# A transformer stack on eight cores: the first network's down projection as Strassen products, with weight sums made by adding transfers

## The chip, the cores and the metric

The kernel runs on 8 cores of one Trainium2 chip, as one program on every core with data of its own. A core has TensorE (PE in the rows: matmuls from on-chip memory into 8 banks of PSUM), VectorE (DVE), ScalarE (ACT), GpSimd (POOL) and SyncE (SP), which issues most transfers. The metric is the device time in microseconds of the slowest core.

## The reference

The reference runs a small model with two layers on a prompt of 512 tokens (with 16 meta tokens ahead of it) and on a second sequence of 64 new tokens. Cut to what matters here:

```
for l in range(2):
    h = h + 0.5 * swiglu(rms_norm(h, norm_ffn1[l]), ffn1_wg[l], ffn1_wu[l], ffn1_wd[l])
    u = rms_norm(h, norm_mix[l])
    h = h + (ab_mixer(u) if l % 2 == 0 else pool_mixer(u))
    h = h + 0.5 * swiglu(rms_norm(h, norm_ffn2[l]), ffn2_wg[l], ffn2_wu[l], ffn2_wd[l])

swiglu(x, wg, wu, wd) = (silu(x @ wg) * (x @ wu)) @ wd
```

The width of the model is 1024, that of the hidden layer 2816, and all is float32. The change touches the first swiglu of layer 0 and above all its product with `wd`, 2816 x 1024.

## The kernel before, in words

Seven cores take a share of the prompt each, the eighth the second sequence. In the first network a core computes 528 token columns (`SLOTS`, two halves of 264 called `HALF`), since the mixer needs keys and states of earlier tokens; after the mixer it goes on with 90 (`WIN`). Layer 0's first network is laid out with features on partitions: 8 chunks of 128 rows for the model (`DC`), 22 for the hidden layer (`FC`).

**Two parts of each number.** A float32 is split into a high and a low part of a rounded type. ScalarE makes the high part of a weight unit (`high_part`, L576), VectorE the low part as the difference (`low_part`, L450; a few on GpSimd). A product is high x high, high x low of the data, and low x high: three matmuls for each pair of weight block and column half (`unit`, `columns` with L1583). `w_high` and `w_low` hold two units (three of a smaller size in the pairs), so `high_part(n)` waits until the high matmuls of unit n - 2 are through (`high_used`) and its low part is made; `low_part(n)` waits for unit n - 2 (`unit_used`).

**Up projection.** The first 6 of the 22 chunks are computed plainly. The other 16 go as 8 pairs through Strassen's algorithm in Winograd's form: seven products of blocks (`block_product`, L1672) in the place of eight. Three of a pair's four weight sums are VectorE's (`s2`, `s3`, `s4`, L1032), the fourth is an adding transfer from memory onto the loaded block, issued by GpSimd when `s3` is done (L1499). VectorE adds the products up (`bank_sum`, L1102), ScalarE takes silu, VectorE multiplies (`hidden_1`, L1055), ScalarE makes `hid_high` (L638) and VectorE `hid_low` (L1059). The order on every engine is written out by hand as one list for each engine, and an engine that waits holds up all that stands behind it in its list. The load of a later block waits for the low part that frees its buffer (`load_of_pair`, L487).

**Down projection.** 16 units of 11 x 128 weight columns (`DN1_W` = 1408): chunk c of the output takes units 2c and 2c + 1, one for each half of the 22 hidden chunks, into two banks (both column halves), 66 matmuls a unit. When a chunk is done VectorE adds half of it to `resid` (L1166), ScalarE makes `x_high` and a square, VectorE `x_low`, GpSimd sums the squares (L1507); these feed the projections of the mixer (from unit `U_AF`), whose first unit takes the chunks in order as they come. SyncE loads the 704 KB units through three buffers (`raw3`). In the midst ScalarE and VectorE compute a few values of 4 columns for the mixer's lower bounds (`lower_bounds`).

## Time and profile before

| What | Value |
|---|---|
| Time, median of 3 runs | 850.87 us (848.41 to 850.97) |
| Time of the profiled execution | 847.9 us |
| Its span, first to last instruction, slowest core | 846.1 us |
| TensorE busy | 809.1 us, 96% |
| VectorE busy | 619.7 us, 73% |
| ScalarE busy | 486.8 us, 58% |
| GpSimd busy | 61.8 us, 7% |
| Moved | 171.76 MB, 203 GB/s on average |

The span of a core runs from its first to its last instruction; the time of the execution holds 1.8 us more around it. A busy share is an average over stages whose limits differ, so it says little about what one stage is worth. Rows name an operation by its line in the kernel, its engine, what it writes and what it reads, partitions x elements, and a count.

### The profile page before, as it was taken

The numbers are of one execution on the slowest core, as the hardware profiler recorded it, in microseconds if no ns is written. First come the engines' busy times: TensorE is split into PE (matmuls) and PEld (weight loads), VectorE is DVE, ScalarE is ACT, GpSimd is POOL, SyncE is SP. The second block draws the span as 40 slices with busy tenths as digits, with TensorE's granted clock in tenths as the row PEclk, the third lists the DMA queues.
The fourth block names the chain that finished last, engine by engine and source line by source line (L and its number), as shares of the span: only waits on it lengthen the run. The fifth ranks groups of instructions, "written<-read, shape, count | busy, mean of one in ns | idle before, by whom it ended". The sixth has DMA issues, their size and how long they took to land.

```text
span 846.1 us, 12685 instructions; the slowest of 8 cores (837.7 to 846.1 us)
## 1 busy us (share of the span) xinstructions
PE 809.1 (96%) x5194; PEld 687.3 (81%) x5194; DVE 619.7 (73%) x711; ACT 486.8 (58%) x546; POOL 61.8 (7%) x46
## 2 busy tenths in 40 slices
PE   7999999999999999999999888899999999899995
PEld 7999999999999999999878766666666666566663
DVE  4787988889893334325688966888878888679884
ACT  5534444444453322224978764877877777487772
POOL 0000000000000001001006521100020000200000
PEclk9999999999999999999999989999999999899998
DMA  8333344444445222216634716999999999999970
GB/s 254 113 139 76 101 127 123 125 125 127 112 149 181 75 98 100 87 52 237 215 108 174 236 50 218 334 342 349 349 325 338 347 344 336 335 347 346 336 274 14
DMA packets 28013, 171.76 MB, mean 203 GB/s; under 512 B 3885, under 2 KB 4781, under 8 KB 10676
## 3 DMA queue, kind: packets, MB, share of 16 engines
q1 hardware_dynamic: 26228, 165.71, 57.0%
q0 software_dynamic: 1152, 4.19, 3.1%
q10 hardware_dynamic: 576, 1.05, 0.5%
q8 instruction: 41, 0.67, 0.3%
q14 instruction: 16, 0.13, 0.1%
HBM read 169.56 MB, written 1.39 MB: 202 GB/s over the span
## 4 chain that ended last, share of the span: by engine, by line
PE 74%; DMA 8%; DVE 7%; issue 4%; ACT 3%; POOL 2%; DVEq 0%; SPq 0%; ACTq 0%; POOLq 0%
PE ps L1583 26%; PE ps L1602 25%; PE ps L1672 10%; PE ps L1893 8%; DMA raw<-in_w_up 7%; DVE w_low L450 3%; ACT w_high L576 2%; DMA resid<-in_x 1%; POOL w_low L450 1%; DVE scratch L1102 1%; DVE w_kept L1032 1%; PE ps L1969 1%; DVE raw L1032 1%; DVE bank_kept L1102 1%; PE ps L1921 1%
## 5 line engine op out<-in xcount | busy, mean ns | idle before, releaser
L576 ACT ACTIVATE w_high<-raw 128x1024 fp32r<-128x1024 f32 (+4 forms) x100 | 145.0, 1458 | 117.0 <-PE ps L1583 56.3
L450 DVE TENSOR_TENSOR w_low<-raw,w_high 128x1024 fp32r<-128x1024 f32 (+4 forms) x95 | 161.8, 1706 | 44.1 <-PE ps L1583 33.7
L450 DVE TENSOR_TENSOR w_low<-raw_more,w_high 128x2048 fp32r<-128x2048 f32 x76 | 173.2, 2283 | 11.1 <-ACT w_high L576 10.9
L576 ACT ACTIVATE w_high<-raw_more 128x2048 fp32r<-128x2048 f32 x78 | 149.6, 1919 | 54.8 <-PE ps L1602 19.3
L1602 PE MATMUL ps<-w_high,tok_high 128*90 128x512 f32 x264 | 106.2, 402 | 0.7 <-DVE tok_low L1438 0.7
L1602 PE MATMUL ps<-w_high,tok_low 128*90 128x512 f32 x264 | 104.4, 395 | 0.0
L1602 PE MATMUL ps<-w_low,tok_high 128*90 128x512 f32 x264 | 72.2, 395 | 2.9 <-DVE w_low L450 2.9
L1583 PE MATMUL ps<-hid_low,w_high 128*128 128x264 f32 x352 | 71.4, 284 | 0.0
L1583 PE MATMUL ps<-hid_high,w_high 128*128 128x264 f32 x352 | 71.3, 284 | 0.0
L1672 PE MATMUL ps<-b_x,w_high 128*128 128x264 f32 x512 | 67.3, 284 | 0.0
L1672 PEld LDWEIGHTS ps<-b_x,w_high 128*128 128x128 f32 x512 | 64.2, 188 | 0.0
L1602 PEld LDWEIGHTS ps<-w_low,tok_high 128*90 128x90 f32 x264 | 41.0, 157 | 23.9 <-DVE w_low L450 4.5
L1602 PEld LDWEIGHTS ps<-w_high,tok_high 128*90 128x90 f32 x264 | 41.4, 157 | 19.7 <-issue 1.0
L1583 PE MATMUL ps<-x_high,w_high 128*128 128x264 f32 x256 | 52.4, 286 | 4.8 <-DVE x_low L977 3.8
L1602 PEld LDWEIGHTS ps<-w_high,tok_low 128*90 128x90 f32 x264 | 41.2, 156 | 17.8
L1583 PEld LDWEIGHTS ps<-hid_low,w_high 128*128 128x128 f32 x352 | 54.6, 188 | 0.0
L1583 PEld LDWEIGHTS ps<-hid_high,w_high 128*128 128x128 f32 x352 | 54.3, 188 | 0.0
L1893 PE MATMUL ps<-w_high,hid_t_high 128*90 128x512 f32 x132 | 52.2, 395 | 0.2
L1583 PE MATMUL ps<-x_low,w_high 128*128 128x264 f32 x256 | 52.0, 284 | 0.0
L1893 PE MATMUL ps<-w_high,hid_t_low 128*90 128x512 f32 x132 | 51.8, 392 | 0.0
L634 ACT ACTIVATE scratch<-scratch 128x528 f32<-128x528 f32 x22 | 14.2, 646 | 58.4 <-DVE scratch L1102 47.2
L1583 PE MATMUL ps<-hid_high,w_low 128*128 128x264 f32 x352 | 45.5, 285 | 0.0
(295 smaller groups left out, 1404.6 us busy)
## 6 DMA issues: line engine op xcount, KB each, us to landing
raw_more<-in_w_up SPq DMA_DIRECT2D x52, 1024.0 KB, 32.4
raw<-in_w_up SPq DMA_DIRECT2D x35, 1024.0 KB, 7.0
raw_more<-in_w_dn SPq DMA_DIRECT2D x26, 1024.0 KB, 26.7
raw<-in_w_dn SPq DMA_DIRECT2D x16, 704.0 KB, 4.0
raw<-in_w_dn SPq DMA_DIRECT2D x7, 1024.0 KB, 27.2
resid<-in_x SPq DMA_DIRECT2D x8, 528.0 KB, 9.6
raw<-in_w_up POOLq DMA_DIRECT2D x8, 512.0 KB, 5.6
raw<-in_w_out SPq DMA_DIRECT2D x4, 1024.0 KB, 5.7
```

Source lines behind the costliest of these rows:

```text
L450: ops.tensor_tensor(share(w_low, n), raw(n), share(w_high, n), ALU.subtract) \
L576: a.activation(share(w_high, n), raw(n), ACT.Copy).then_inc(high_done, 1)
L634: a.activation(work[:, 0], work[:, 0], ACT.Silu).then_inc(s["silu_done"], 1)
L1032: v.tensor_tensor(out, a, b, op).then_inc(s["w_summed"], 1)
L1102: v.tensor_tensor(out, kept, pair(product_bank(i, p)), ALU.add).then_inc(s["post_done"], 1)
L1583: ins = mm(ps[:, bank + half, 0:HALF], w[:, m, k], x[:, k_of + k, half * HALF:(half + 1) * HALF], start=(first and k == 0 and i == 0), sto ...
L1602: ins = mm(ps[0:n, bank, 0:w.shape[2]], x[:, k_of + k], w[:, k], start=(first and k == 0 and i == 0), stop=(last and k == w.shape[1] - 1))
L1672: ins = mm(ps[:, product_bank(i, p) + m, 0:HALF], w[:, m, k], b_parts[p][:, j, k], start=(first and k == 0 and j == 0), stop=(last and k = ...
L1893: ins = mm(ps[0:WIN, bank + b, :], x[:, 2 * i + k], w[:, k, b], start=(first and k == 0 and j == 0), stop=(last and k == 1))
L1921: last = transpose(ps[:, 4 + j % 2, i * WIN:(i + 1) * WIN], hid_tok[0:WIN, j % 2, i * P:(i + 1) * P], ident[0:WIN, 0:WIN])
L1969: last = mm(ps[0:WIN, g // 2, g % 2 * 256:(g % 2 + 1) * 256], pooled_t[:, 2 * g + k], w_pool[:, g, k], start=(k == 0), stop=(k == 1))
```

## The change

The 2816 x 1024 matrix is cut into 4 column pairs q of 256 outputs, each with four blocks A11, A12, A21, A22 of 11 x 128 x 128 weights, and the hidden layer into even and odd chunks and left and right column halves. Seven products D2, D1, D5, D6, D3, D7, D4, each over the four q, replace the eight block products: 28 units of 11 weight blocks on one column half, 33 matmuls a unit, into one bank each. The products run in the outer loop, q in the inner.

Weights: D2, D1 and D4 use blocks as loaded. D5 uses A21 + A22, made by an adding transfer of A22 onto the loaded A21 (`x_spare[q]`). For D6 ScalarE negates `x_spare[q]` in place and GpSimd adds A11 by another transfer; for D3 a third adds A12. D7's sum is VectorE's (`third_sum`). Features: VectorE makes four sums per chunk pair in the up projection (`hidden_sums`) and one more in D1 (`h_sum`); the high and low parts of a product's features are made one product ahead (`h_high_part` on ScalarE, `h_low_part` on VectorE), those of D2 and D1 in the up projection by ScalarE and GpSimd (`first_high_parts`, `first_low_parts`), where `hidden_high_1` and `hidden_low_1` go. VectorE adds each product into `resid` (`post`), some by way of `u_down`; even chunks are complete with D3, odd ones with D4. GpSimd sums the squares after its transfers. The lower bounds move to units 9 to 11, and several semaphores are merged.

```diff
-U_AF = U_DN1 + 2 * DC
+D2, D1, D5, D6, D3, D7, D4 = range(PRODUCTS)
+A11, A12, A21, A22 = range(4)
+DOWN_UNITS = PRODUCTS * DOWN_PAIRS
...
+DOWN_ORDER = [2 * q for q in range(DOWN_PAIRS)] + [2 * q + 1 for q in range(DOWN_PAIRS)]
+POSTS_OF = {D2: 1, D1: 1, D5: 1, D6: 2, D3: 1, D7: 2, D4: 1}
+K_PARTS = slice(0, 6), slice(6, KF)
...
+            hid = sb("hid", [P, FC, SLOTS], F32, fifth)
+            h_parts = sb("h_parts", [P, 2, 2, KF, HALF], F32R, fifth)
...
+        h_of = {D2: h21, D1: h11, D5: h11, D6: h11, D3: h22, D7: h12, D4: h21}
+        ring = [raw3[:, 0, 0:DN1_W], tok_spare[:], raw3[:, 1, 0:DN1_W], raw3[:, 2, 0:DN1_W]]
...
+        def added(engine, turn, q):
+            done, earlier = ("s1_odd_in", 0) if q % 2 else ("s1_in", PAIRS)
+            engine.wait_ge(s[done], 16 * (earlier + 2 * turn + q // 2 + 1))
...
+            def load_ring(q, block):
+                sync.dma_start(ring[q], d["w_dn1"][4 * q + block]).then_inc(ring_in[q][0], 16)
+            def load_spare(k, q):
+                sync.dma_start(x_spare[:, k], d["w_dn1"][4 * q + A21]).then_inc(x_spare_in[k], 16)
...
+            for q in range(DOWN_PAIRS):
+                wait_low(sync, down(D2, q))
+                load_ring(q, A11)
+                if q == 0:
+                    sync.wait_ge(unit_used, U_DN1)
+                load_spare(q, q)
+            for q in range(2):
+                load_spare(4 + q, q)
+            for q in range(2, DOWN_PAIRS):
+                sync.wait_ge(s["down_summed"], q - 1)
+                load_spare(4 + q % 2, q)
+            for q in range(DOWN_PAIRS):
+                wait_low(sync, down(D7, q))
+                load_ring(q, A22)
...
+            def first_high_parts(p, ks, count):
                 act.wait_ge(s["hid_done"], count)
-                a.activation(hid_high[:, f], work[:, 1], ACT.Copy).then_inc(s["hid_high_done"], 1)
+                a.activation(h_parts[:, p, 0, ks], h_of[p][:, ks], ACT.Copy).then_inc(s["h_high"], 1)
...
+                    k = PLAIN // 2 + i - 1
+                    first_high_parts(D1, slice(k, k + 1), PLAIN + 2 * i)
...
+                k = PLAIN // 2 + i
+                first_high_parts(D2, slice(k, k + 1), PLAIN + 2 * i + 1)
+                if i == 1:
+                    for p in (D2, D1):
+                        first_high_parts(p, slice(0, PLAIN // 2), PLAIN)
...
+            def down_high_part(p, q):
+                if p in (D5, D6, D3):
+                    added(act, p - D5, q)
+                elif p == D7:
+                    act.wait_ge(s["down_summed"], q + 1)
+                else:
+                    ring_landed(act, p, q)
+                high_part(down(p, q))
+            def h_high_part(p, part):
+                act.wait_ge(unit_used, down(p - 1, 0))
+                if p != D3:
+                    act.wait_ge(s["h_summed"], UP_SUMS + (part + 1 if p == D6 else 0))
+                a.activation(h_parts[:, p % 2, 0, K_PARTS[part]], h_of[p][:, K_PARTS[part]], ACT.Copy) \
+                    .then_inc(s["h_high"], 1)
+            def x_part(pos):
+                c = DOWN_ORDER[pos]
+                x_ready(act, pos)
+                x_high_part(1, c)
+                square(pos, c)
+            down_high_part(D2, 1)
+            for j in range(DOWN_UNITS):
+                if j + 2 < DOWN_UNITS:
+                    down_high_part(*divmod(j + 2, DOWN_PAIRS))
+                else:
+                    high_part(U_DN1 + j + 2)
+                p, q = divmod(j, DOWN_PAIRS)
+                if q == DOWN_PAIRS - 1 and p + 2 < PRODUCTS:
+                    h_high_part(p + 2, 0)
+                if q == 0 and D2 < p < D4:
+                    h_high_part(p + 1, 1)
+                if p == D1:
+                    act.wait_ge(unit_used, down(p, q) + 1)
+                    a.activation(u_down(q), ps[:, j % 8, 0:HALF], ACT.Copy).then_inc(s["down_copied"], 1)
+                if 9 <= j < 13:
+                    wait_low(act, down(D5, j - 9))
+                    a.activation(x_spare[:, j - 9], x_spare[:, j - 9], ACT.Copy, scale=-1.0).then_inc(s["down_copied"], 1)
+                if j == LB_TURN:
                     act.wait_ge(s["lb_exp_done"], 1)
                     a.activation(lb_e, lb_e, ACT.Exp).then_inc(s["lb_exp_done"], 1)
+                if j == LB_TURN + 1:
                     act.wait_ge(s["lb_done"], 1)
                     a.activation(ln_free, lb, ACT.Ln, scale=-1.0, bias=ones[:, 0:1])
                     a.activation(ln_lb, lb_e, ACT.Ln).then_inc(s["ln_done"], 1)
-                if (n - U_DN1) % 2:
-                    c = (n - U_DN1) // 2
-                    x_high_part(1, c)
-                    square(1, c)
+                if p == D3 and q in (1, 2):
+                    x_part(q - 1)
+                if p == D7 and q in (1, 2):
+                    x_part(q + 1)
+                if p == D4:
+                    x_part(DOWN_PAIRS + q)
...
+            def h_sum(out, x, y, ks, after=0):
+                if after:
+                    dve.wait_ge(s["h_summed"], after)
+                h_sums[0] += 1
+                v.tensor_tensor(out[:, ks], x[:, ks], y[:, ks], ALU.subtract).then_inc(s["h_summed"], 1)
+            def hidden_sums(ks, lows):
+                dve.wait_ge(s["h_low"], lows)
+                earlier = h_sums[0]
+                h_sum(h11, h12, h11, ks)
+                h_sum(h21, h22, h21, ks)
+                h_sum(h12, h22, h12, ks, earlier + 1)
+                h_sum(h21, h21, h11, ks, earlier + 2)
...
+                if i == 2:
+                    hidden_sums(slice(0, PLAIN // 2), 5)
...
-                hidden_low_1(PLAIN + 2 * i + 1, PLAIN + 2 * i + 1)
+                if i:
+                    k = PLAIN // 2 + i - 1
+                    hidden_sums(slice(k, k + 1), 2 * i + 2 - (i == 1) * 2)
...
+            def add_to(out, x, factor):
+                v.scalar_tensor_tensor(out, x, factor, out, ALU.mult, ALU.add).then_inc(s["down_posted"], 1)
+            def post(p, q):
+                if p > D2:
+                    dve.wait_ge(s["down_posted"], posts_until(p - 1, q))
+                out = ps[:, (p * DOWN_PAIRS + q) % 8, 0:HALF]
+                two = ps[:, (p * DOWN_PAIRS + q) % 8:(p * DOWN_PAIRS + q) % 8 + 1, 0:HALF].to_broadcast([P, 2, HALF])
+                left, right = slice(0, HALF), slice(HALF, SLOTS)
+                even, odd = resid[:, 2 * q], resid[:, 2 * q + 1]
+                if p == D1:
+                    dve.wait_ge(s["down_copied"], q + 1)
+                if p in (D2, D1):
+                    add_to(even[:, left], out, 0.5)
+                if p == D5:
+                    add_to(resid[:, 2 * q:2 * q + 2, right], two, 0.5)
+                if p == D6:
+                    dve.wait_ge(s["down_copied"], q + 1)
+                if p in (D6, D7):
+                    v.tensor_tensor(u_down(q), u_down(q), out, ALU.subtract if p == D6 else ALU.add).then_inc(s["down_posted"], 1)
+                    dve.wait_ge(s["down_posted"], posts_until(p, q) - 1)
+                if p == D6:
+                    add_to(even[:, right], u_down(q), 0.5)
+                if p == D7:
+                    add_to(split(odd), u_down(q).rearrange("p (o n) -> p o n", o=1).to_broadcast([P, 2, HALF]), 0.5)
+                if p == D3:
+                    add_to(even[:, right], out, 0.5)
+                if p == D4:
+                    add_to(odd[:, left], out, -0.5)
+            def third_sum(q):
+                dve.wait_ge(x_spare_in[4 + q % 2], 16 * (q // 2 + 1))
+                wait_low(dve, down(D1, q))
+                v.tensor_tensor(ring[q], ring[q], x_spare[:, 4 + q % 2], ALU.subtract).then_inc(s["down_summed"], 1)
+            def h_low_part(p, part):
+                ks = K_PARTS[part]
+                dve.wait_ge(s["h_high"], FIRST_LOWS + 2 * (p - D5) + part + 1)
+                v.tensor_tensor(h_parts[:, p % 2, 1, ks], h_of[p][:, ks], h_parts[:, p % 2, 0, ks], ALU.subtract) \
+                    .then_inc(s["h_low"], 1)
+            hidden_sums(slice(KF - 1, KF), FIRST_LOWS)
+            for j in range(DOWN_UNITS):
+                p, q = divmod(j, DOWN_PAIRS)
+                dve.wait_ge(unit_used, down(p, q) + 1)
+                if p == D2:
+                    dve.wait_ge(resid_in[q], 32)
+                if j == DOWN_UNITS - 1:
+                    post(p, q)
+                    x_low_part(1, DOWN_ORDER[-1])
+                low_part(dve, v, U_DN1 + j + 2)
+                if j < DOWN_UNITS - 1:
+                    post(p, q)
+                if q < 2 and D1 <= p < D4:
+                    h_low_part(p + 1, q)
+                if p == D1 and q >= 2:
+                    if q == 2:
+                        dve.wait_ge(s["h_low"], FIRST_LOWS + 2)
+                    h_sum(h11, h22, h11, K_PARTS[q - 2])
+                if p in (D6, D3) and q >= 2:
+                    third_sum(2 * (p - D6) + q - 2)
+                if j == LB_TURN:
+                    bounds_difference()
+                if j == LB_TURN + 1:
+                    bounds()
...
+                if p == D7 and q:
+                    x_low_part(1, DOWN_ORDER[q - 1])
+                if p == D4 and q == 0:
+                    x_low_part(1, DOWN_ORDER[3])
+                if p == D4 and q < DOWN_PAIRS - 1:
+                    x_low_part(1, DOWN_ORDER[DOWN_PAIRS + q])
...
+            first_lows = [0]
+            def first_low_parts(p, ks):
+                first_lows[0] += 1
+                pool.wait_ge(s["h_high"], first_lows[0])
+                g.tensor_tensor(h_parts[:, p, 1, ks], h_of[p][:, ks], h_parts[:, p, 0, ks], ALU.subtract) \
+                    .then_inc(s["h_low"], 1)
+            add_second_block(0)
+            for i in range(PAIRS):
+                k = PLAIN // 2 + i
+                if i:
+                    first_low_parts(D1, slice(k - 1, k))
+                if i < PAIRS - 1:
+                    add_second_block(i + 1)
+                first_low_parts(D2, slice(k, k + 1))
+                if i == 1:
+                    for p in (D2, D1):
+                        first_low_parts(p, slice(0, PLAIN // 2))
+            first_low_parts(D1, slice(KF - 1, KF))
+            for turn, block in enumerate((A22, A11, A12)):
+                for q in range(DOWN_PAIRS):
+                    if turn or q >= 2:
+                        added(pool, turn if q >= 2 else turn - 1, (q - 2) % DOWN_PAIRS)
+                    if turn == 0:
+                        pool.wait_ge(x_spare_in[q], 16)
+                    if turn == 1:
+                        pool.wait_ge(s["down_copied"], DOWN_PAIRS + q + 1)
+                    if turn == 2:
+                        wait_low(pool, down(D6, q))
+                    g.dma_start(x_spare[:, q], d["w_dn1"][4 * q + block], accum_op=ALU.add) \
+                        .then_inc(s["s1_odd_in" if q % 2 else "s1_in"], 16)
...
+            def down_product(p, q):
+                def products(w, parts, first, last):
+                    w = w.rearrange("p (k n) -> p k n", n=P)
+                    for k in range(KF):
+                        if p >= D5 and q == 0 and first and k in (0, K_PARTS[1].start):
+                            pe.wait_ge(s["h_low"], FIRST_LOWS + 2 * (p - D5) + 1 + (k > 0))
+                        for j in range(parts):
+                            ins = mm(ps[:, (p * DOWN_PAIRS + q) % 8, 0:HALF], w[:, k], h_parts[:, p % 2, j, k],
+                                     start=(first and k == 0 and j == 0), stop=(last and k == KF - 1))
+                    return ins
+                unit(down(p, q), lambda w: products(w, 2, True, False), lambda w: products(w, 1, False, True))
+            for p in range(PRODUCTS):
+                for q in range(DOWN_PAIRS):
+                    if q == 0 and p in (D2, D1):
+                        pe.wait_ge(s["h_low"], FIRST_LOWS - (p == D2))
...
+                    if p >= D5:
+                        pe.wait_ge(s["down_posted"], posts_until(p - 2, q))
+                        if p - 2 == D1:
+                            pe.wait_ge(s["down_copied"], q + 1)
+                    down_product(p, q)
...
-        "w_dn1": column_units(i["ffn1_wd"][0]).reshape(DC, P, 2, DN1_W).swapaxes(1, 2).reshape(2 * DC, P, DN1_W),
+        "w_dn1": column_units(i["ffn1_wd"][0]).reshape(DC, P, KF, 2, P).transpose(0, 3, 1, 2, 4).reshape(2 * DC, P, DN1_W),
```

## Rows read from the trace of the kernel before

**Rows 1.** Page of the profile, span and totals: busy us (share) xinstructions.

```profile
span 846.1 us, 12685 instructions; the slowest of 8 cores (837.7 to 846.1 us)
...
PE 809.1 (96%) x5194; PEld 687.3 (81%) x5194; DVE 619.7 (73%) x711; ACT 486.8 (58%) x546; POOL 61.8 (7%) x46
```

**Rows 2.** Chain of waits in order of time: start us, us, what.

```profile
138.79 6.12 DMA raw<-in_w_up
...
194.10 58.67 PE ps L1672 x480
252.76 136.33 PE ps L1583 x1120
```

**Rows 3.** Busy time by stretch: us, then busy us of each engine, granted clock, DMA share, GB/s.

```profile
152.00:173.00 21.00, 20.30 (x168) 20.12 (x167) 17.99 (x22) 9.76 (x13) 0.86 (x1) 1.00 0.42 126
...
252.70:381.00 128.30, 128.30 (x1056) 128.30 (x1055) 46.26 (x43) 37.03 (x38) 7.97 (x6) 1.00 0.30 101
...
545.00:600.00 55.00, 55.00 (x250) 37.26 (x249) 49.13 (x40) 41.54 (x37) 0.00 (x0) 1.00 1.00 345
```

**Rows 4.** Groups by form, 252 to 385 us: count | busy us, mean ns | idle us before.

```profile
L450 DVE TENSOR_TENSOR w_low<-raw,w_high 128x1408 fp32r<-128x1408 f32 x16 | 25.9, 1621 | 28.5 <-PE ps L1583 27.4 <-ACT w_high L576 1.1
L576 ACT ACTIVATE w_high<-raw 128x1408 fp32r<-128x1408 f32 x15 | 20.7, 1383 | 62.5 <-PE ps L1583 39.8 <-issue 22.7
...
L1166 DVE SCALAR_TENSOR_TENSOR resid<-ps,resid 128x528 f32<-128x528 f32 x8 | 5.7, 708 | 47.5 <-PE ps L1583 47.5
```

**Rows 5.** Line L1499, GpSimd's adding transfers, whole span: min/median/max.

```profile
L1499 POOL DMA_DIRECT2D raw<-in_w_up x8: 856/866/1028, 73.6 to 230.1; - x8
...
DMA to landing us min/median/max: 5.5/5.6/6.3
```

**Rows 6.** DMA queues (packets, MB, share) and issues (count, KB, median us to landing).

```profile
q0 software_dynamic: 1152, 4.19, 3.1%
...
raw<-in_w_dn SPq DMA_DIRECT2D x16, 704.0 KB, 4.0
...
raw<-in_w_qi SPq DMA_DIRECT2D x2, 520.0 KB, 3.5
```

**Rows 7.** Timeline, 144.5 to 147 us: start us, us, engine, line, operation.

```profile
144.99 1.23 DVE L1032 TENSOR_TENSOR w_kept<-raw 128x1024 f32<-128x1024 f32 x1 [2.73 <-DMA raw<-in_w_up]
...
146.51 0.86 POOL L1499 DMA_DIRECT2D raw<-in_w_up  x1 [20.69 <-DVE w_kept L1032]
```

**Rows 8.** Groups by form, 107 to 252 us, columns as in rows 4.

```profile
L576 ACT ACTIVATE w_high<-raw 128x1024 fp32r<-128x1024 f32 x34 | 35.2, 1056 | 14.5 <-PE ps L1672 11.6 <-DVE raw L1032 2.9
...
L1032 DVE TENSOR_TENSOR w_kept<-raw 128x1024 f32<-128x1024 f32 x13 | 15.9, 1222 | 13.0 <-DMA raw<-in_w_up 13.0
```

**Rows 9.** Busy time by stretch of 2 us, columns as in rows 3.

```profile
486.00:488.00 2.00, 0.00 (x0) 0.00 (x0) 1.90 (x6) 1.22 (x4) 2.00 (x5) 1.00 0.79 180
488.00:490.00 2.00, 0.96 (x5) 0.94 (x6) 1.93 (x3) 1.45 (x3) 0.92 (x1) 0.60 0.81 344
...
494.00:496.00 2.00, 2.00 (x9) 0.96 (x9) 1.25 (x4) 1.24 (x4) 0.00 (x0) 0.70 0.00 0
496.00:498.00 2.00, 2.00 (x21) 2.00 (x20) 1.93 (x7) 1.27 (x3) 0.63 (x2) 1.00 0.00 0
```

**Rows 10.** Timeline of VectorE, up projection.

```profile
240.17 0.70 DVE L1059 TENSOR_TENSOR hid_low<-scratch,hid_high 128x528 fp32r<-128x528 f32 x1
240.79 1.22 DVE L1032 TENSOR_TENSOR w_kept<-raw 128x1024 f32<-128x1024 f32 x1
```

**Rows 11.** Timeline of GpSimd, 450 to 490 us.

```profile
472.95 0.62 POOL L1536 TENSOR_TENSOR scratch<-mixer 128x256 f32<-128x256 f32 x1 [6.25 <-DVE mixer L1221]
```

**Rows 12.** Timeline of VectorE and GpSimd at two chunks of x_low.

```profile
287.02 1.32 POOL L1507 TENSOR_TENSOR scratch<-scratch 128x528 f32<-128x528 f32 x1 [56.05 <-ACT scratch L591]
...
287.08 1.84 DVE L977 SCALAR_TENSOR_TENSOR x_low<-resid,gains,x_high 128x528 fp32r<-128x528 f32 x1
...
382.84 0.77 DVE L977 SCALAR_TENSOR_TENSOR x_low<-resid,gains,x_high 128x528 fp32r<-128x528 f32 x1 [0.81 <-ACT x_high L584]
```

## Blind prediction, on record before the changed kernel ran

> **What bounds the kernel now.** I read the page's totals first: TensorE is busy for 96% of a span of 846.1 us [rows 1]. The chain of waits in order of time then says where that matters. Here the reader is to see one unbroken piece of TensorE work from 252.8 to 389.1 us, which holds the whole down projection, and before it pairs in whose cycle a weight load shows [rows 2]. The busy time by stretch confirms it: in 252.7 to 381.0 TensorE is full at clock 1.00 with 1056 matmuls, so one costs 128.3 / 1056 = 0.1215 us, while VectorE has 46.3 us of work, ScalarE 37.0 and GpSimd 8.0; the up projection is another matter, with VectorE at 18.0 of 21 us in a pair [rows 3]. So matmuls taken out of the down projection come off the end one for one, as long as the other engines deliver within the shorter time; in the up projection VectorE has little room.
>
> **What it removes.** 16 units of 66 matmuls become 28 units of 33: 924 instead of 1056. That is 132 x 0.1215 = 16.0 us less; a unit lasts 33 x 0.1215 = 4.0 us, the stage 112.3 us.
>
> **What each engine must do in 4.0 us.** From the forms of this stage a low part of 1408 columns costs VectorE 1.62 us, a high part ScalarE 1.38 us, and an update of resid with one PSUM input 0.71 us for 528 columns [rows 4]. By the slope between 528 and 1408 columns (1.04 ns a column) VectorE takes about 0.43 us for 264 columns, 1.8 for 1584, 1.5 for 1320. A unit of D1 then asks 1.6 + 0.4 + 1.8 = 3.8 us of VectorE, one of D6 1.6 + 0.8 + 1.8 = 4.2, one of D7 with its x_low up to 5; a low part is wanted some 6.7 us after the unit two before it ends, so lags of a few us are covered. I cost this at nothing. SyncE has 20 loads for 16, GpSimd 12 adding transfers: 32 x 704 KB = 23.1 MB in some 135 us, 170 GB/s, where a later stage moves 345 [rows 3]; D1's loads and the first turn of adds (issued from unit 0 on, wanted from iteration 6, 26 us later) are covered by the 32 us of D2 and D1.
>
> **The second turn of adds is not covered.** ScalarE's loop takes high_part(j+2) in iteration j, and unit 12 (D6, q = 0) is iteration 10. It reads x_spare[0] after A11 was added to minus the sum; the negation of x_spare[0] is at the end of iteration 9, after high_part(11), and GpSimd issues the add after it. The same holds for q = 1, 2, 3: each high part waits for an add that the iteration just before it released, and the next negation stands behind this wait in ScalarE's queue. So the four adds cannot overlap; behind the waiting high part stand the negation, the halves of h_parts for D3 and the bounds, VectorE's low part waits for it, and TensorE for both. In the up projection no one noticed the same kind of transfer, since it is asked for half a pair later.
>
> The price of a turn: the adding transfer of 512 KB takes 5.5 to 6.3 us from issue to landing, median 5.6 [rows 5]. Its queue held the engines for 3.1% of 846.1 us in 8 transfers, 3.28 us each [rows 6]; scaled to 704 KB that is 4.5, and with the remaining 2.3 us it lands in L = 6.8 us. Bounds: 5.5 (no dearer than the smallest seen) and 7.7 (all of 5.6 scaled). Nearest to 6.8 are rows of the same kind, so I take that. Handing over from an engine's end to GpSimd's issue takes 0.3 us (144.99 + 1.23 = 146.22 to 146.51) [rows 7], to ScalarE I take 0.1. High part and negation: 1.38 + 1.32 (back to back). So a turn is 6.8 + 0.4 + 2.7 = 9.9 us against 4.0. From 1024 and 1408 columns ScalarE's slope is 0.85 ns a column [rows 4, 8]: 1.5 us for 1584, 1.3 for 1320; these h_high parts for D3 fall into two of the turns (iterations 11 and 12).
>
> Starts: the negation ends 1.4 us into unit 10, the add lands at 8.5, the high part is done 9.9 to 10.0 us after unit 10's start, where 8.0 was wanted: 2.0 us late. Then unit 13: 9.9 - 4.0 = 5.9; unit 14: 5.9 + 1.5 = 7.4; unit 15: 5.9 + 1.3 = 7.2. Sum 22.5, or 4L - 4.7: 17.3 at L = 5.5, 26.1 at 7.7. The third turn (D3) needs no negation and is released a whole product ahead: at most 0.5 us.
>
> These gaps also touch the clock. In 486 to 488 TensorE did nothing; in 488 to 490 the granted clock was 0.60 on average, and it was back at 1.00 in 496 to 498 [rows 9]: the level went from 2.4 to 1.2 GHz and stayed low until about 495.2 (0.70 over 494 to 496), 6.2 us after the restart at 489.0 (0.96 us busy before 490). Units 12 to 14 hide a slow unit behind ScalarE's turn; unit 15 does not. 6.2 us at half speed do 3.1 us of work, so it ends 3.1 us later (0 if the clock holds).
>
> **A page weighed against it.** The shortest adding transfer here takes 5.5 us for 512 KB [rows 5]. The Trainium skill (DMA: Bandwidth & Descriptors, section Anatomy of one DMA) has a GpSimd-issued DMA at 2.0 us plus bytes at 436 GB/s. By that 704 KB land in an estimated 3.65 us, the turn's stall would be 9.9 us and the whole would end 4 us faster than before; the row is of an add, and I go by the row.
>
> **The up projection.** In a pair's cycle (load of the next block, its sum, low parts, down to the low part that frees the buffer) VectorE is idle only in the wait for the load, 13.0 us in six pairs [rows 8]; from low part to landing 6.12 us [rows 2]. One hid_low in the cycle goes: -0.62 (240.17 to 240.79) [rows 10]. hidden_sums, four of about 0.36 (0.43 less the 0.08 by which neighbours overlap), stand where one hid_low and 0.5 us of waiting stood: +0.2. New are two low parts per pair on GpSimd, 0.62 us each (256 columns) [rows 11]. Such an operation stops VectorE: x_low took 1.84 us beside GpSimd's add that had begun 0.06 us earlier, and 0.77 alone [rows 12]. If each of the two holds VectorE up, the pair is 0.85 us longer, over 7 pairs 6; if both slip under operations with a PSUM input, 0.4 us shorter, which full TensorE in the last pairs cuts to some 2 in all. The sums of the plain columns (four of about 1 us, GpSimd's two, ScalarE's two ahead of a high part) cost one time 0 to 2. Between -2 and +8 I take half of the blocking: 7 x 0.2 + 1.1 = +2.5.
>
> **The sum.** -16.0 + 22.5 + 3.1 + 2.5 = +12.1 us. The profiled execution took 847.9 us with 846.1 between first and last instruction; 860.0. The median of the three timed runs stands 3.0 above the profiled one, so I say 863.
>
> **Rivals.**
> *The adds land like plain loads* (other side). Place: ScalarE's wait in iterations 10 to 13. Plain loads of 520 and 704 KB land in 3.5 and 4.0 us [rows 6]; then the stall is 4L - 4.7 = 9.3 to 11.3, without a fall of the clock: 847.9 - 16.0 + 9.3 + 2.5 = 843.7, to 845.7. With the median's 3.0: 847 to 849. It ends faster from L = 4.5 down. Against it: eight adds, none under 5.5. The skill's figure above is this case. 0.10.
> *All at the short end.* L = 5.5, clock held, VectorE wins in the up projection: 847.9 - 16.0 + 17.3 - 2 = 847.2, no change (850 with the 3.0). 0.12.
> *VectorE and GpSimd bind the up projection.* +8 there instead of +2.5: 865.5, with L = 7.7 869 (869 to 872 with the 3.0). For it: VectorE at 18 of 21 us; against: GpSimd may wait instead. 0.16.
> *Another wait that I have put at nothing* (D2's start on the last pair's low parts, VectorE's lag in D7) adds some us to the forecast; 0.04, above the range.
>
> **How the numbers follow.** Forecast 0.58, with a range of its own of 856 to 868. About 0.3%, 2.6 us, is what a measurement can tell here. Faster: most of the first rival, and little of the second: 0.08. Same: the rest of the first and most of the second: 0.12. Slower: 0.80. The range for 8 in 10 leaves out the first rival, part of the second, and the far end of the third: 851 to 872.
>
> **What would show it.** The stretch of matmuls in the down projection holds 924. The transfers of the second turn land near 6.8 us and follow one another with ScalarE's negation and high part between; TensorE's waits for w_high in D6 are about 2, 6, 7 and 7 us, the granted clock falls there, and nothing like it stands in D5 or D3. The pair's cycle is within 20.5 to 22.2 us, and GpSimd's low parts have stretched VectorE operations beside them. I am wrong if the adds of one turn overlap, if an add of 704 KB lands in under 4.5 us, or if the up projection moves by more than 8 us.

## The result and the profile after

The changed kernel takes 867.93 us in the median of four runs (867.7 to 869.38), the kernel before 850.54 beside it (848.41 to 850.97): a ratio of 1.0213, 95% interval 1.0192 to 1.0234. The forecast was slower, 863 us, in a range of 851 to 872; the figure was 4.9 us too low. The slowest core's span grew from 846.1 to 866.2 us. The first four experiments ran on a chip that granted every kernel less clock (the kernel before took 878.8 us there), so they are read by stage and on cores that held a high clock in it; the last four ran on a chip like the first, where two of the fifth experiment's six runs (899.3 and 911.1 us, one die at a clock of 0.81 to 0.86) are left out.

The page, span and totals, and the queue of the adding transfers, after (before: [rows 1, 6]):

```profile
span 866.2 us, 12619 instructions; the slowest of 8 cores (856.9 to 866.2 us)
...
PE 804.9 (93%) x5062; PEld 680.5 (79%) x5062; DVE 680.1 (79%) x781; ACT 515.3 (59%) x572; POOL 99.9 (12%) x76
...
q0 software_dynamic: 2880, 12.85, 8.5%
```

TensorE has less to do, and stands idle longer. Where, the busy time by stretch says; the stretches are the pairs, D2 to D5, the units around D6, and the rest of the down projection (before: [rows 3]):

```profile
core 3: us, PE busy (x) PEld busy (x) DVE busy (x) ACT busy (x) POOL busy (x), PEclk, DMA share, GB/s
85.00:258.70 173.70, 166.40 (x1346) 165.11 (x1345) 160.27 (x185) 79.43 (x98) 30.47 (x24) 0.99 0.43 124
258.70:299.00 40.30, 38.97 (x321) 38.54 (x320) 27.23 (x29) 19.71 (x19) 4.22 (x5) 1.00 0.95 275
299.00:350.00 51.00, 34.20 (x207) 33.46 (x206) 22.60 (x28) 20.31 (x18) 6.08 (x7) 0.77 0.50 86
350.00:400.50 50.50, 49.30 (x404) 48.69 (x402) 44.64 (x44) 29.18 (x28) 10.04 (x6) 1.00 0.52 150
```

Before and after the third row TensorE is nearly full (97 and 98%): its units last 3.98 us and the promised 16 us are there. In the third row 207 matmuls, some 25 us of work at that pace, take 51 us. The down projection as a whole lasts 141.9 us (258.68 to 400.54) for 128.6 before (252.60 to 381.2): +13.3. The loss that comes first in time is in the pairs: the down projection starts 6.1 us later. The other 0.7 us lie behind the stage.

The chain of waits in order of time, second turn of adds (start us, us, what), shows the order that the prediction wrote down: copy, negation, add, copy:

```profile
300.60 1.37 ACT w_high L664
301.97 1.28 ACT x_spare L837
303.29 0.49 issue
303.78 6.45 DMA x_spare<-in_w_dn
310.25 1.38 ACT w_high L664
311.63 1.28 ACT x_spare L837
312.95 0.49 issue
313.44 6.64 DMA x_spare<-in_w_dn
...
325.03 6.48 DMA x_spare<-in_w_dn
```

Three of the turn's four transfers land in 6.45 to 6.64 us (taken: 6.8); the fourth, issued half a microsecond ahead of the third turn's first add, takes 7.4. The handover to GpSimd takes 0.5 us, once 0.8 (taken: 0.3). The starts of units 12 to 15 are 3.5, 5.8, 7.5 and 7.8 us late, each counted from 3.98 us after the start of the unit before (taken: 2.0, 5.9, 7.4, 7.2). The granted clock follows the waits; busy time by stretch, core 3, columns as above:

```profile
310.00:315.00 5.00, 3.12 (x14) 3.15 (x15) 2.82 (x6) 4.25 (x5) 0.86 (x1) 0.63 0.02 4
...
325.00:330.00 5.00, 2.36 (x20) 2.14 (x18) 0.00 (x0) 0.00 (x0) 0.86 (x1) 1.00 0.71 118
...
345.00:350.00 5.00, 5.00 (x28) 5.00 (x29) 4.97 (x5) 1.38 (x1) 0.86 (x1) 0.62 1.09 190
350.00:355.00 5.00, 5.00 (x44) 5.00 (x43) 4.44 (x6) 2.81 (x2) 0.86 (x1) 1.00 0.88 162
```

Between 345 and 350 TensorE is busy throughout and does 28 matmuls, in the next 5 us 44: a mean clock of 0.62 says that most of the 5 us passed at the lower level (1.2 instead of 2.4 GHz). Only unit 15, at 345, pays for it, 1.9 us. Units 12 to 14 run in part at the lower level too, but there the next unit waits for ScalarE's turn anyway.

The pairs: VectorE's starts of the block sum that closes each pair's cycle stand 21.9, 26.4, 22.0, 21.7, 21.6, 20.9 us apart, 20.4 to 21.6 before. One pair loses 4.8, the others up to 1.3, and the first, where the plain chunks' low parts are gone, wins. The timelines of VectorE and of GpSimd in that long pair, with one line each from the next pair for comparison (start us, us, engine, line, operation, count, idle before):

```profile
126.01 1.22 DVE L1173 TENSOR_TENSOR raw<-raw,w_kept 128x1024 f32<-128x1024 f32 x1
127.15 5.40 DVE L1252 TENSOR_TENSOR hid<-hid 128x264 f32<-128x264 f32 x4
...
137.73 1.78 DVE L1173 TENSOR_TENSOR w_kept<-raw 128x1024 f32<-128x1024 f32 x1
...
142.93 3.65 DVE L1252 TENSOR_TENSOR hid<-hid 128x792 f32<-128x792 f32 x4
...
153.52 1.45 DVE L1252 TENSOR_TENSOR hid<-hid 128x264 f32<-128x264 f32 x4
```

```profile
126.64 5.27 POOL L1725 TENSOR_TENSOR h_parts<-hid,h_parts 128x264 fp32r<-128x264 f32 x3 [2.35 <-ACT h_parts L725]
137.20 1.23 POOL L1725 TENSOR_TENSOR h_parts<-hid,h_parts 128x264 fp32r<-128x264 f32 x1 [5.29 <-ACT h_parts L725]
...
153.00 3.73 POOL L1725 TENSOR_TENSOR h_parts<-hid,h_parts 128x264 fp32r<-128x264 f32 x1 [2.37 <-ACT h_parts L725]
```

At 126.64 GpSimd starts three low parts, one of 264 columns and the plain chunks' two of 792, and VectorE's four sums of 264 columns beside them take 5.40 us; in the next pair the same four take 1.45, and there GpSimd's low part is the one that is held up (3.73 us). At 142.93 the plain chunks' own sums take another 3.65. Both stand in VectorE's queue ahead of what frees the next block.

### The profile page after: what moved, and what is told of

The parts are those of the page before. It is cut to its first block, busy times and chain, and to the rows that moved or that the text cites. A ratio compares the mean times of both kernels' runs of the same rounds, so it can differ in the third digit from the quotient of the medians.

```text
span 866.2 us, 12619 instructions; the slowest of 8 cores (856.9 to 866.2 us)
## 1 busy us (share of the span) xinstructions
PE 804.9 (93%) x5062; PEld 680.5 (79%) x5062; DVE 680.1 (79%) x781; ACT 515.3 (59%) x572; POOL 99.9 (12%) x76
## 4 chain that ended last, share of the span: by engine, by line
PE 36%; DMA 14%; DVE 7%; issue 6%; ACT 5%; POOL 2%; DVEq 0%; ACTq 0%; POOLq 0%
PE ps L1853 23%; PE ps L2159 5%; DMA x_spare<-in_w_dn 4%; DMA raw_more<-in_w_up 4%; DVE w_low L511 4%; DMA raw<-in_w_up 4%; PE ps L1834 3%; ACT w_high L664 2%; DMA raw<-in_w_dn 2%; PE ps L1954 2%; POOL w_low L511 1%; PE ps L2235 1%; DVE h_parts L1356 1%; ACT x_spare L837 1%; DVE hid L1252 1%
## 5 line engine op out<-in xcount | busy, mean ns | idle before, releaser
L664 ACT ACTIVATE w_high<-raw 128x1024 fp32r<-128x1024 f32 (+4 forms) x96 | 139.6, 1461 | 75.4 <-PE ps L1834 20.0
L511 DVE TENSOR_TENSOR w_low<-raw,w_high 128x1024 fp32r<-128x1024 f32 (+4 forms) x91 | 156.2, 1719 | 20.3 <-ACT w_high L664 16.5
L1954 PE MATMUL ps<-h_parts,w_high 128*128 128x264 f32 x616 | 87.6, 302 | 18.2 <-ACT w_high L664 18.1
L1954 PEld LDWEIGHTS ps<-h_parts,w_high 128*128 128x128 f32 x616 | 84.0, 206 | 19.5 <-issue 17.8
L1853 PEld LDWEIGHTS ps<-w_high,tok_high 128*90 128x90 f32 x264 | 41.4, 157 | 20.4 <-ACT w_high L664 1.2
L1834 PEld LDWEIGHTS ps<-x_high,w_high 128*128 128x128 f32 x256 | 40.2, 191 | 6.5 <-issue 4.9
L511 DVE TENSOR_TENSOR w_low<-x_spare,w_high 128x1408 fp32r<-128x1408 f32 x12 | 19.5, 1622 | 30.2 <-ACT w_high L664 17.1
L1954 PE MATMUL ps<-h_parts,w_low 128*128 128x264 f32 x308 | 42.6, 287 | 0.3 <-DVE w_low L511 0.3
```

Source lines behind the costliest of these rows:

```text
L511: ops.tensor_tensor(share(w_low, n), raw(n), share(w_high, n), ALU.subtract) \
L664: a.activation(share(w_high, n), raw(n), ACT.Copy).then_inc(high_done, 1)
L1834: ins = mm(ps[:, bank + half, 0:HALF], w[:, m, k], x[:, k_of + k, half * HALF:(half + 1) * HALF], start=(first and pos == 0 and i == 0), s ...
L1853: ins = mm(ps[0:n, bank, 0:w.shape[2]], x[:, k_of + k], w[:, k], start=(first and k == 0 and i == 0), stop=(last and k == w.shape[1] - 1))
L1954: ins = mm(ps[:, (p * DOWN_PAIRS + q) % 8, 0:HALF], w[:, k], h_parts[:, p % 2, j, k], start=(first and k == 0 and j == 0), stop=(last and ...
```

## The experiments

**Negations two units sooner.** The four negations move from ScalarE's iterations 9 to 12 to 7 to 10, and with them the moment at which GpSimd may start each add.

```diff
-                if 9 <= j < 13:
-                    wait_low(act, down(D5, j - 9))
+                if 7 <= j < 11:
+                    wait_low(act, down(D5, j - 7))
```

> ScalarE's four negations go from its iterations 9 to 12 of the down projection to 7 to 10, and so the second turn's adds; nothing else changes. Theory: the 26.2 us that units 12 to 15 of the changed kernel lost are the price of the place of the negation, which there lies behind the very weight copy that waits for the add before, so that four adds of 6.5 us stand in a row in ScalarE's order. Then nearly all of it comes back: 868 - 26 = 842 us, 840 to 847, faster than the kernel before (850.5), and the granted clock holds 1.00 over units 12 to 16. Rival, adds too slow whatever their place (the transfers share the 16 DMA engines with the loads of x_spare and of the ring, where the first turn's adds took 11.5 us in the median): the wait only moves to units 10 to 13, and the time stays at 858 or more. Rival, clock: the half clock after the waits is most of the loss; then it comes back with the waits too, so this run does not part it from the theory.

On core 6, whose mean clock is 0.948, the down projection lasts 117.0 us (253.40 to 370.42); core 6 of the changed kernel needs 142.4. Units 12 to 15 start 0.9, 0.6, 0.1 and 0.0 us late instead of 3.5, 5.6, 7.7 and 6.8, at clock 1.00. TensorE's waits for the weight copy, and the copy's for the transfer, first in the changed kernel, then here, core 6 of each (us in all, times, longest):

```profile
ACT w_high L664 <- DMA x_spare<-in_w_dn: 33.1, 8, 7.6
...
PE ps L1954 <- ACT w_high L664: 19.8, 6, 5.9
```

```profile
ACT w_high L664 <- DMA x_spare<-in_w_dn: 10.6, 5, 4.4
...
PE ps L1954 <- ACT w_high L664: 2.2, 3, 1.1
```

The place of the negation costs 25.4 us. The matmuls are the same, and the second turn's adds land no faster (6.4 to 8.9 us, where the changed kernel's core 6 has 6.4 to 6.7); they are only released sooner, and so the rival of adds too slow whatever their place is refuted. The whole took 874.39 us on that chip, where the kernel before took 878.82; the last two runs below have the same kernel and the changed one on the other chip.

**Negations ahead of the copy.** The same three lines, moved within iteration j ahead of `down_high_part` of unit j + 2.

```diff
+                if 9 <= j < 13:
+                    wait_low(act, down(D5, j - 9))
+                    a.activation(x_spare[:, j - 9], ...)
                 if j + 2 < DOWN_UNITS:
                     down_high_part(*divmod(j + 2, DOWN_PAIRS))
```

> The negations stay in iterations 9 to 12, but each stands ahead of the weight copy of that iteration instead of behind it: ScalarE does not wait for add q-1 before it negates block q. Theory (the order on ScalarE, not the unit, costs the time): an add then has some 20 us from its negation to its copy, three times its 6.5 us, and the stall is gone: 842 us, 840 to 848. Rival, the adds need the two units more that the first run gives them (they land in more than 8 us each once two of them are in flight): a stall of some us in each of four units stays, 850 to 860. If it stays as it was: 868, and the order is not the cause.

882.5 us beside 878.82: no full recovery. The expectation's 20 us from a negation to its copy were wrongly reckoned, as only one iteration, a unit of 4.0 us, lies between them. The down projection is 128.85 us on core 6, 13.5 less than the changed kernel and 11.9 more than the run above; units 12 to 15 start 2.2, 3.4, 1.8 and 2.3 us late. With the negation ahead of the copy, the negation of block q+1 still stands behind the copy of block q-1, so two units of 4.0 us must hold one round of negation, handover, add and copy (1.4 + 0.5 + 6.5 + 1.4 = 9.8 us): 0.9 us a unit. What is lost beyond that no run takes apart; in the trace the second and the third negation also stand behind the small values of the lower bounds, for which ScalarE waits 2.6 and 1.7 us for VectorE. The expectation's rival, adds that land in more than 8 us, does not hold here: these four, hardly in flight together, take 6.3 to 7.4. So about half of the cure lies in the order on ScalarE, and the other half in the distance.

**Second turn without the addition.** GpSimd copies A11 instead of adding it (turn 1 only); the sums -(A21 + A22) are left out of what D6 and D3 multiply.

```diff
-  g.dma_start(x_spare[:, q], ..., accum_op=ALU.add)
+  g.dma_start(x_spare[:, q], ..., **({} if turn == 1 else {"accum_op": ALU.add}))
```

> The second turn's four transfers (A11 into the spare blocks) copy instead of adding: D6 is then computed from A11 alone, and D3 from A12 + A11, so the sums -(A21 + A22) are left out of the output. Order and waits are those of the changed kernel. Theory: the stall is four times the transfer's time plus what surrounds it, so it falls by four times the difference: if a plain transfer of 704 KB lands in 4 to 4.5 us instead of 6.5, by 8 to 10 us, to 858 to 860, and the cost of adding itself is seen. Rival, that an add lands like a plain load and the 6.5 us are the issue by GpSimd: no change, 867 to 868.

GpSimd's issues of that turn on core 0 (start us, us, idle before):

```profile
297.04 0.56 POOL L1751 DMA_DIRECT2D x_spare<-in_w_dn  x1 [13.76 <-ACT x_spare L837]
304.57 0.54 POOL L1751 DMA_DIRECT2D x_spare<-in_w_dn  x1 [6.97 <-ACT x_spare L837]
313.89 0.54 POOL L1751 DMA_DIRECT2D x_spare<-in_w_dn  x1 [8.77 <-ACT x_spare L837]
```

The four copies land in 4.3, 4.5, 5.0 and 6.3 us, where the adds on core 0 of the changed kernel take 6.4, 6.6, 6.3 and 7.3: 6.4 us less in all. The starts of units 12 to 15 are late by 16.7 us in all instead of 23.4, 6.7 less. So the stall does go with the four landings, and its rival, no change, is refuted. The stage falls to 132.9 us on core 0 from 141.5, 8.6 less; the other 1.9 us stand at later units. At the shortest, 704 KB copied by GpSimd land in 4.3 us, near the 4.0 of a plain load in [rows 6], and an add takes 2.0 us more. The time was 890.09 us beside 878.82, 1.3% above where the changed kernel is 2.1% above.

**First low parts on VectorE.** The subtraction of `first_low_parts` goes from GpSimd to VectorE, at the places where the kernel before made its low parts.

```diff
-                g.tensor_tensor(h_parts[:, p, 1, ks], h_of[p][:, ks], h_parts[:, p, 0, ks], ALU.subtract)
+                v.tensor_tensor(h_parts[:, p, 1, ks], h_of[p][:, ks], h_parts[:, p, 0, ks], ALU.subtract)
```

> The low parts of the first two products' features, which GpSimd computes in the up projection, are computed by VectorE, at the places where the kernel before computed its low parts, the plain chunks' ones at the end of the second pair; GpSimd only issues adds there. Theory: GpSimd's subtractions of two SBUF operands and VectorE's hold each other up (GpSimd's 264 wide take 1.2 us where 0.62 was expected, VectorE's s4 beside them 1.78 instead of 1.22, the plain sums waited for 5.3 us ones), so with VectorE alone the up projection loses 6.1 us less 2 to 4: 864 to 866. Rival, VectorE is simply full there (each pair carries 0.4 us of low parts more than before and four sums of 1.46): the up projection gets no shorter or 1 to 3 us longer, 868 to 871.

Groups by form in the pairs (count | busy us, mean ns | idle before), changed kernel, then this one:

```profile
L1725 POOL TENSOR_TENSOR h_parts<-hid,h_parts 128x264 fp32r<-128x264 f32 x12 | 17.1, 1422 | 46.1 <-ACT h_parts L725 46.1
L1173 DVE TENSOR_TENSOR w_kept<-raw 128x1024 f32<-128x1024 f32 x11 | 16.8, 1528 | 8.8 <-DMA raw<-in_w_up 8.8
L1252 DVE TENSOR_TENSOR hid<-hid 128x264 f32<-128x264 f32 x24 | 14.9, 679 | 0.0
```

```profile
L1173 DVE TENSOR_TENSOR w_kept<-raw 128x1024 f32<-128x1024 f32 x11 | 13.4, 1220 | 7.0 <-DMA raw<-in_w_up 7.0
...
L1252 DVE TENSOR_TENSOR hid<-hid 128x264 f32<-128x264 f32 x24 | 8.7, 424 | 0.0
...
L1260 DVE TENSOR_TENSOR h_parts<-hid,h_parts 128x264 fp32r<-128x264 f32 x12 | 5.1, 424 | 0.0
```

VectorE does GpSimd's twelve low parts in 5.1 us and gets back 6.2 on the sums and 3.4 on the block sums: more work in less time. The long pair falls from 26.4 to 24.9 or 25.0 us on every core, the later ones from some 21.0 to 20.5 on the core that waits least for loads. The up projection falls from 168.9 to 169.9 us (the four quicker cores of the changed kernel) to 166.7 and 168.2 (the two quick cores that held clock 1.00 here): some 2 us, the lower end of the 2 to 4 of the theory. The whole took 894.4 us beside 878.82, on a chip where two cores held a clock of 0.88, so the 864 to 866 us expected were not tested. What stays of the long pair, 4.5 us, I put down to the plain chunks' work bunched in it; the next run spreads it.

**Leaner sums, and the negations sooner.** Three edits together: the negations as in the first run, the first low parts on VectorE as in the fourth, and fewer sums. Only h12 - h11 is formed in the pairs; h22 - h12 goes into units 1 and 2 of the down projection, one subtraction from D6's features stands in units 10 and 11 for the two others, and the plain chunks are spread over three pairs.

```diff
-                h_sum(h21, h22, h21, ks)
-                h_sum(h12, h22, h12, ks, earlier + 1)
-                h_sum(h21, h21, h11, ks, earlier + 2)
...
+                if p == D2 and q in (1, 2):
+                    h_sum(h12, h22, h12, K_PARTS[q - 1], UP_SUMS)
+                if p == D5 and q >= 2:
+                    h_sum(h21, h11, h21, K_PARTS[q - 2], UP_SUMS + 4)
```

> Three edits together, read apart by stage. The negations two units sooner, as in the first run. First low parts on VectorE, as in the fourth, the plain chunks' spread over the second, third and fourth pair. In the up projection only the sum h12 - h11 is formed; h22 - h12 is formed in units 1 and 2 of the down projection, and the last one as the sum of D6 less h21, one subtraction for two, in units 10 and 11. Theory (the up projection lost its time to two-operand work on VectorE, and in the third pair because all of the plain chunks' stood there): VectorE carries 1.08 us per pair for low parts and sums where the kernel before carried 1.24, so the pairs last as before (20.3 on cores that wait for no load), the third 21 to 22 instead of 26.4, the first 18.8; the up projection 163 to 164 on such cores instead of 169; the down projection 117 as in the first run. Together 5 us less than the first run. Rival, the pairs' length is set by the adding transfers or the loads: then the third pair falls and the others stay at 20.9, 3 us less than the first run. Rival, VectorE has no room in units 1, 2, 10, 11: the down projection gives 1 to 4 us back.

843.1 us in the median of four runs (844.56 of all six); 0.9886 of the kernel before (0.9858 to 0.9914). The up projection lasts 163.5 us on the four quicker cores, as in the kernel before (163.2 to 163.6), the pair that was long 21.3 to 21.8, the others 20.2 to 21.3. The down projection does not change much in sum (116.5 to 119.6 us on the eight cores, 117.0 to 121.0 with the negations alone on this chip): unit 13 starts 2.3 us late instead of 0.6, since ScalarE's copy for it stands behind the small values of the lower bounds, which VectorE makes only after its new sum, and on five cores a lower clock then costs 1.6 us more; units 0 and 18 win about as much. The first theory holds for the pairs, the last rival in part for the down projection. How much of the pairs' gain comes from the leaner sums and how much from the spread, this run does not say.

**Small work elsewhere.** The kernel of the fifth run with two edits: the second unit's weight copy ahead of the last silu, and the small work of the lower bounds in units 1 to 3.

```diff
-LB_TURN = 9
+LB_TURN = 1
...
+            ring_landed(act, D2, 1)
+            high_part(U_DN1 + 1)
             silu_of_pair(PAIRS - 1, True)
             first_high_parts(D1, slice(KF - 1, KF), FC)
...
-            down_high_part(D2, 1)
```

> The kernel of the fifth run, and two edits in the down projection: ScalarE makes the second unit's weight copy ahead of the last silu instead of behind it, and the small work of the lower bounds (two table loads and VectorE's chain) moves from units 9 to 11 to units 1 to 3. Theory: the 1.1 us that unit 1 waits and the 1.5 us of units 11 to 13 in the first run go, the down projection lasts 114.5 to 115.5, and the whole 2 us less than the fifth run. Rival, the silu that comes later delays VectorE's second low part and the wait moves into unit 1's low half: no gain, or 1 us lost.

0.9889 of the kernel before (0.9867 to 0.9912), 843.36 us: no gain that can be told from the fifth run, where 2 us were expected. On the slowest core units 0 to 13 do last 4.0 to 4.4 us each, so the waits named are gone, but units 18 and 19 (D3) then last 6.4 and 5.6. The down projection is 117.9 us there and 115.2 to 115.7 on the three best cores, near the 114.5 to 115.5 expected. The slowest core's busy time in units 11 to 17, columns as above, and its adding transfers:

```profile
300.00:330.00 30.00, 29.83 (x246) 29.65 (x246) 28.35 (x27) 16.85 (x13) 5.19 (x6) 1.00 1.00 180
```

```profile
L1752 POOL DMA_DIRECT2D x_spare<-in_w_dn x12: 862/862/874, 266.7 to 323.2; - x12
its engine sat idle before it (us, times) until:
  DMA x_spare<-in_w_dn: 71.2, 10
...
who waited for it (us, times):
...
  ACT w_high L664: 16.6, 8
...
DMA to landing us min/median/max: 6.3/8.3/13.0
```

The 16 DMA engines are busy in full and move 180 GB/s, and GpSimd waits for landings, hardly for ScalarE: in this stretch its issues are 3.6 to 4.6 us apart for units of 4.0. So the adds themselves look like the next bound, which units that come sooner only meet sooner; no run here tests that by itself.

**Beside the changed kernel.** The kernel of the first run and the changed kernel on the chip of the last two runs.

> The kernel of the first run once more, beside the changed kernel, since that run's chip granted a lower clock to most cores. Theory: the changed kernel less 25 us, as the down projection of the core with the best clock said (117.0 us against 142): 843, below the kernel before by 0.8%. Rival, a busier TensorE is granted less clock on every chip: half of it is given back, 852 to 856.

> The changed kernel as it is, on the same chip as the three others: 2.1% slower than the kernel before by the theory, if the chip's clock is that of the first comparison.

The changed kernel: 871.37 us, ratio 1.0221 (1.0194 to 1.0247). The negations sooner: 849.31 us, 0.9962 (0.9944 to 0.9979), 22.1 us less and slightly faster than the kernel before; 843 were expected, 25 less than the 868 of the first chip. On the slowest core the down projection lasts 119.0 us for 142.4 of the changed kernel's slowest. D3's adds take 2.0 us of what is missing to 25 (units 16 and 18 last 5.0 us each); the granted clock is 1.00 in the stage, so the rival of a busier TensorE that is granted less clock does not hold here.

## Why the prediction came out as it did

The mechanism was right, and the removal and the second turn's price were nearly so; three terms were mis-sized, and two waits had been put at nothing.

1. *What bounds the kernel, and the removal.* 924 matmuls in place of 1056, units of 3.98 us. Right.
2. *The second turn of adds.* Forecast 22.5 us, measured 24.6 by the units' starts (3.5, 5.8, 7.5, 7.8). L, 6.8 scaled from the queue's share, was 6.45 to 6.64 in three adds and 7.4 in the fourth; the handover was 0.2 us dearer, once 0.5. The miss is above all unit 12: 3.5 instead of 2.0. In iteration 8 ScalarE's copy of D6's features (1.3 us) waits 0.8 us for VectorE's sum and stands ahead of unit 11's copy, so the first negation ends at 303.25, 2.8 us into unit 10 and not 1.4. VectorE's lag, which I had called covered for the low parts, reaches ScalarE through a sum, and of such feature copies I had counted D3's alone.
3. *The clock.* Taken 3.1 us, was 1.9. The place was right (unit 15 alone); 1.9 us lost at half speed are some 3.8 us at the lower level, an estimate, where I had taken 6.2 from the stretch at 488.
4. *The up projection.* Taken +2.5 in a range of -2 to +8, was +6.1. The step that failed is the price of GpSimd's low parts and of the plain columns. I halved the blocking; it happens nearly each time. Taken was 0.62 us for a low part; it took 1.42 on average in the pairs, and 0.75 to 0.77 for the two after them, so GpSimd is slowed beside VectorE as well. And the plain columns, "one time 0 to 2", cost 4.8, since two engines' work on them met in one pair: its cycle of 26.4 us is the one outside the 20.5 to 22.2 that I had named.
5. *Waits put at nothing.* Unit 1 waits 1.2 us behind the last silu; D4 and the unit after it lose about 1.9; a ring load costs 0.4.

The sum by these: 2.1 (turn) - 1.2 (clock) + 3.6 (pairs) + 3.5 (waits) = 8.0 us above the 860.0 for the profiled execution, which took 868.02; the units, 3.98 us each for 4.01, and 0.7 us lost behind the stage about cancel. Then the 3.0 us by which the median stood above the profiled run of before did not come back: the median after is its profiled time. That 863 was 4.9 us off and not 8 is therefore luck, as those 3.0 us, which belong to no step of the mechanism, made up for part of the miss.

*The rivals.* The adds landing like plain loads: refuted for adds by 6.45 us, and true of a copy by 4.3, as the third run shows. By the Trainium skill (DMA: Bandwidth & Descriptors, section Anatomy of one DMA) a copy of 704 KB by GpSimd would land in an estimated 3.65 us; the run has 4.3 for it at the shortest, and the add is 2.0 longer. All at the short end: no part of it came, as the adds took 6.45 us and more, the clock fell and the up projection lost. The up projection bound by VectorE and GpSimd: it had 0.16, and of its +8 came 6.1, so it was the nearer description of that stage. Another wait put at nothing: it had 0.04, and 3.5 us came of it.

## What to carry to other kernels

When a transfer is released by one engine and awaited by the same engine, count how many units lie between the two places in that engine's queue, and set their time against the whole round of transfer, handover and copies: one unit of 4 us for a round of 9.9 us cost 25 us, three units cost 1.6. One-time work that is moved "into the slack" of a loop is better spread over its turns than put into one: here the spread, with leaner sums, took the longest pair from 26.4 to some 21.5 us. It is also worth asking which sums can be formed later from one that is needed anyway. After the first stall has gone, ask at once which transfer's throughput comes next: here it seems to be that of twelve adds at the full share of the DMA engines.

## What the runs showed of the hardware

- Subtractions of two SBUF operands (SBUF is the on-chip memory that holds the operands) on GpSimd and VectorE at the same time hold each other up: 264 columns take VectorE 424 ns with GpSimd out of the way and 679 on average in the changed kernel's pairs, where GpSimd takes 1422; VectorE alone did both parts of the work in less time. The Trainium skill (SBUF — State Buffer, section Who interferes with whom) has one shared port pair of the two, which works as an exclusive lock, and puts VectorE's operations with two SBUF inputs against GpSimd's reads under it; by that rule such a sum waits for GpSimd's whole instruction, and the trace agrees: of the four sums at 127.15 two take 2.11 us each beside GpSimd's two instructions of 2.1 us, and the last, with none beside it, 0.42. It goes the other way too: a low part of GpSimd that starts at 153.00 takes 3.73 us and ends 0.6 us after VectorE's next four sums and low part, which run at full pace.
- An adding transfer of 704 KB issued by GpSimd lands 2.0 to 2.2 us later than a copy (6.3 to 6.5 against 4.3 us at the shortest), and issuing it takes GpSimd 0.86 us instead of 0.54; a stretch mostly of adds fills all 16 DMA engines at 180 GB/s, where [rows 3] show 345 for plain loads.
- The cores of one run differ by their loads: before, four cores take 163.2 to 163.6 us for the up projection, the other four 166.6 to 168.0, at the same clock; VectorE's waits for the next block's load are at most 2.1 us on the first and up to 3.4 on the others. Of the cores 0 and 1, 2 and 3, 4 and 5, 6 and 7 one is quick and one slow in both profiles: 0, 3, 5 and 7 are quick before, 1, 2, 5 and 6 after. What decides which, no run here shows. The slowest core's wait for weights is not that of a typical one.
